# Gate stage of a hybrid encoder layer: ScalarE's sigmoid moved ahead of a weight split, two loads moved to an earlier turn

**Profile.** The page is one execution under the profiler, slowest core; times in us unless marked ns, Lnnn a source line. Parts: engine busy times, 40 slices in busy tenths (PEclk is TensorE's granted clock), DMA queues, the critical chain, the costliest instruction groups (busy, mean ns, idle before and its releaser), DMA issues.

```text
span 3143.8 us, 48188 instructions
## 1 busy us (share of the span) xinstructions
PE 2867.9 (91%) x15143; PEld 2415.2 (77%) x15143; DVE 2253.3 (72%) x4052; ACT 1419.4 (45%) x2746; POOL 660.4 (21%) x396
## 2 busy tenths in 40 slices
PE   4777779998998868999999999989999999999997
PEld 3666666564654457999889889879999999999996
DVE  5976515663763577889999989867676777777676
ACT  3432134442212396456666666734444444444443
POOL 3103015320210002433333333421111111111110
PEclk9988999999999999999999999999999999999998
DMA  6527632211333327765766666599777777777773
GB/s 249 192 107 297 234 127 81 80 55 54 112 119 130 121 108 262 225 200 180 235 223 214 203 227 235 168 372 327 274 279 271 282 273 279 272 282 275 273 278 118
DMA packets 227748, 651.70 MB, mean 207 GB/s; under 512 B 15328, under 2 KB 132448, under 8 KB 202464
## 3 DMA queue, kind: packets, MB, share of 16 engines
q1 hardware_dynamic: 188960, 447.47, 41.2%
q0 software_dynamic: 19200, 136.32, 12.1%
q10 hardware_dynamic: 19520, 67.11, 5.5%
HBM read 591.60 MB, written 59.24 MB: 207 GB/s over the span
## 4 chain that ended last, share of the span: by engine, by line
PE 48%; issue 24%; DVE 10%; POOL 8%; DMA 4%; DVEq 3%; ACT 2%; SPq 1%; PEld 0%; PEldq 0%; POOLq 0%; ACTq 0%
PE ps L810 33%; POOL v_lo L1949 8%; PE ps L522 6%; PE ps L537 4%; DVE arena L1411 3%; DMA gate_in<-gate_scratch 1%; DMA arena<-in_weights 1%; DMA ring<-in_weights 1%; PE ps L711 1%; PE ps L593 1%; PE ps L515 1%; PE ps L784 1%; DVEq L1551 1%; DVE small L1529 1%; DVE small L1527 1%
## 5 line engine op out<-in xcount | busy, mean ns | idle before, releaser
L810 PE MATMUL ps<-h_b,u_hi 128*128 128x384 f32 x2048 | 525.5, 337 | 10.7 <-DVE u_lo L1687 10.7
L810 PE MATMUL ps<-v_hi,c_hi 128*128 128x512 f32 x1280 | 502.1, 392 | 4.3 <-POOL v_lo L1949 4.1
L810 PE MATMUL ps<-v_lo,c_hi 128*128 128x512 f32 x1280 | 501.8, 392 | 0.0
L810 PE MATMUL ps<-v_hi,c_lo 128*128 128x512 f32 x1280 | 500.7, 391 | 0.0
L1949 POOL TENSOR_TENSOR v_lo<-raw_v,v_hi 128x1024 fp32r<-128x1024 f32 x128 | 318.7, 2490 | 677.0 <-ACT v_hi L1156 677.0
L810 PEld LDWEIGHTS ps<-h_b,u_hi 128*128 128x128 f32 x2048 | 375.7, 189 | 21.5 <-issue 7.0
L810 PE MATMUL ps<-h_a,u_hi 128*128 128x256 f32 x2048 | 384.4, 288 | 6.6 <-DVE u_lo L1687 6.6
L1167 ACT CAST c_hi<-coef 128x256 fp32r<-128x256 f32 (+1 forms) x256 | 117.8, 460 | 588.9 <-PE ps L810 320.3
L810 PE MATMUL ps<-h_b,u_lo 128*128 128x384 f32 x1024 | 345.4, 337 | 0.0
L537 PE MATMUL ps<-n_hi,w_hi 128*128 128x256 f32 (+1 forms) x704 | 265.6, 377 | 71.1 <-DVE arena L1621 26.3
L810 PEld LDWEIGHTS ps<-h_a,u_hi 128*128 128x128 f32 x2048 | 322.0, 193 | 10.3 <-DVE u_lo L1687 7.2
(11 more groups left out here) (187 smaller groups left out, 5169.0 us busy)
## 6 DMA issues: line engine op xcount, KB each, us to landing
raw_u<-in_table SPq DMA_DIRECT2D x256, 512.0 KB, 5.3
raw_v<-in_table SPq DMA_DIRECT2D x256, 512.0 KB, 4.1
ring<-in_weights SPq DMA_DIRECT2D x44, 2048.0 KB, 7.9
gate_scratch<-staged ACTq DMA_DIRECT2D x8, 4096.0 KB, 13.6
arena<-in_weights ACTq DMA_DIRECT2D x24, 1024.0 KB, 9.6
gate_in<-gate_scratch SPq DMA_DIRECT2D x64, 384.0 KB, 5.6
gate_in<-gate_scratch SPq DMA_DIRECT2D x64, 256.0 KB, 4.3
gate_scratch<-staged ACTq DMA_DIRECT2D x2, 3840.0 KB, 16.8
```

What stands on the lines that cost most here:

```text
L810: last = mm(out, a, b_, start=start and x == 0, stop=stop and x == len(pairs) - 1, skip_group_check=True)
```

**Timings so far.**

- time, median of 3 runs: 3143.03 us (3142.96 to 3153.05)
- the profiled execution's own time: 3145.57 us
- its span: 3143.8 us
- TensorE busy: 2867.9 us (91%)
- VectorE busy: 2253.3 us (72%)
- ScalarE busy: 1419.4 us (45%)
- GpSimd busy: 660.4 us (21%)
- mean granted clock of TensorE: 0.973 of full speed

**Computes.**

```python
mod = jax.nn.silu(c) @ w_ada[l] + b_ada[l]
sh1, sc1, gt1, sh2, sc2, gt2 = [m[:, None, :] for m in jnp.split(mod, 6, axis=-1)]
h = _rmsnorm(x, g_norm1[l]) * (1 + sc1) + sh1
proj = h @ w_in[l]
y_pool = _multiscale_pool(proj[..., :POOL_DIM], pool_w[l], pool_scale[l]) @ w_pool_out[l]
y_att = _diff_attention(proj[..., POOL_DIM:], cos, sin, lam, g_sub[l], lam_init) @ w_att_out[l]
gates = jax.nn.sigmoid(h @ w_gate[l] + b_gate[l])
g_pool, g_att = jnp.split(gates, N_BRANCHES, axis=-1)
x = x + gt1 * ((g_pool * y_pool + g_att * y_att) @ w_out[l])
h2 = _rmsnorm(x, g_norm2[l]) * (1 + sc2) + sh2
x = x + gt2 * _peer(h2, w_peer_q[l], peer_keys[l], peer_u[l], peer_v[l])
return _rmsnorm(x, g_final)
```

**Change tried.** ScalarE no longer makes the third tile's `w_hi` before the first sigmoid: `gate_weights(2)` moves into the loop, behind the sigmoid of tile 0, so that each tile's sigmoid stands ahead of the weights two tiles on. In group 0 (`two` is 1 there alone) the first two calls of `load_later` move from the start of the stage into the last turn of the attention, behind the first transposed copy (`turned_out(0)`) and ahead of the second.

```diff
@@ -1045,6 +1045,8 @@
                         mix_out(3)
                         if two:
                             turned_out(0)
+                            for c in range(2):
+                                load_later(c)
                     if do_att and not two:
                         turned_out(1)
                         expo(2)
@@ -1087,11 +1089,6 @@
                         act.wait_ge(gate_done, 2 * KC * g + 2 * c + m - 1)
                         split_weights(m, b + 9 + c, m)
 
-                gate_weights(2)
-                if g == 0:
-                    for c in range(2):
-                        load_later(c)
-
                 for c in range(KC):
                     act.wait_ge(z_done, 8 * g + c + 1)
                     if c >= 2:
@@ -1100,7 +1097,7 @@
                         last = A(expd[:, c % 2, m, 0:S], ps[:, zbanks[c % 2][m], 0:S], ACT.Sigmoid,
                                  bias=par[:, V_BGATE + 8 * m + c:V_BGATE + 8 * m + c + 1])
                     last.then_inc(sig_done, 1)
-                    if 3 <= c + 2 < KC:
+                    if c + 2 < KC:
                         gate_weights(c + 2)
                     if g == 0 and 1 <= c < KC - 1:
                         load_later(c + 1)
```

**Predicted.** The prediction took the gate stage's path to run through VectorE's branches, with TensorE busiest over the whole span. About 9 us from group 0 and 9.5 us from group 1 made 18.5 us, hence 3124.5 us, range 3115 to 3133.

**Effect.** About level: a run takes 0.35% less time than it did.

| | before | after |
|---|---|---|
| median | 3145.21 us (7 runs, 3142.80 to 3153.05) | 3136.01 us (7 runs, 3132.46 to 3137.45) |
| span of the profiled execution | 3143.8 us | 3135.6 us |
| last row sum of group 0, from the start of the first transposed copy | 129.8 us | 122.8 us |
| group 1: third weight unit's first cast | 785.97 us | 779.62 us |
| group 1: end of the gate stage | 925.61 us | 915.61 us |

The ratio after to before, taken over all runs, is 0.9965 (95% interval 0.9954 to 0.9975; the two medians alone give 0.9971), which is 8 to 14 us: faster, but by less than 0.5%, and outside the forecast range of 3115 to 3133 us.

A forecast was written before the change was run, and what follows sets the result against it.

The forecast's parts named there:

- the second group's term: Group 1's gate stage: first sigmoid could start at 778.25 instead of 787.98 us, 9.7 us, counted as 9.5 us.
- VectorE's searches follow without a gap: Group 1's gate stage: VectorE's searches follow the earlier sigmoid directly, so 9.5 of 9.7 us count.
- The first group was to give 9 us: Group 0's gate stage: 14 us of wait, 9.5 us after the loads' cost, about 9 us after the third tile's load.
- The wait taken away: Group 0's first sigmoid could start near 238.9 us, when its product is done, instead of at 252.95: 14 us.
- The loads in their new turn: Group 0: two load pairs behind the first transposed copy stall ScalarE's queue again, though less, estimated at 4.5 us.
- From there VectorE sets the pace: Group 0, after the first sigmoid's gain: VectorE paces the rest, and about 9 us of gain remains.
- all but half a microsecond: Group 0: VectorE should find the third tile's load nearly as early; half a microsecond is taken off.
- The way to the other side: Group 0 gains nothing, group 1 only half: about 3138 us; any result within 0.5% had chance 0.29.

**Why the prediction was wrong.**

The change made the kernel faster, by about 9 us between the medians (8 to 14 us by the interval of the ratio), where 18.5 us were forecast: 9 us from the gate stage of the first group (group 0) and 9.5 us from that of the second (group 1). In the traces the first group gave 7.0 us and the second 3.7 us. The main cause of the miss is the second group's term, put at 2.6 times what it measured, because TensorE held that stage as tightly as VectorE did. In absolute times the second group's stage ends 10.0 us earlier, of which 6.35 us were already there when its third weight unit landed; the spans of the two traces differ by 8.2 us, within what single executions vary.

**The second group was to give 9.5 us and gave 3.7 us.** The prediction saw that the first sigmoid had stood behind the casts of the weights two tiles on, and that VectorE's chain of branches and searches could start as much earlier as the sigmoid. That happened: the sigmoid there started at 771.58 us instead of 789.27, 17.7 us earlier, 11.3 us of it its own. The forecast had 9.7 us for this, since it took the start of the table load in front (787.98) for the sigmoid's. The step that failed is "VectorE's searches follow without a gap", that is, that VectorE alone set the pace and every microsecond of its early start would arrive at the end. ScalarE's timeline of the kernel before shows what it overlooked; each sigmoid waits for TensorE:

```profile
816.05 1.26 ACT L1100 ACTIVATE arena<-ps,par 128x512 f32<-128x512 f32 x2 [9.26 <-PE ps L522]
...
922.02 1.26 ACT L1100 ACTIVATE arena<-ps,par 128x512 f32<-128x512 f32 x2 [19.93 <-PE ps L522]
```

These are five tiles, 21.2 us each. The tile's gate products take 10.9 us and its branch products 10.3 us, back to back. VectorE needed 43.0, 41.5 and 36.2 us for two tiles (branches at 790.69, 833.69, 875.14 and 911.34 us), TensorE 42.4 us. VectorE came in late, caught up, and the two chains met at the end: the last sigmoid started at 922.02 us and took 1.26 us, and VectorE's last branch started at 923.50 us, right behind a search. The chain of waits of the kernel before names only VectorE, which came last:

```profile
789.27 1.27 ACT arena L1100 x2
790.69 0.69 DVE arena L1618
...
922.74 0.69 DVE sel L1393
923.50 0.69 DVE arena L1618
```

With VectorE 11 us ahead, TensorE is the limit at once; the first and the last sigmoid of the changed kernel:

```profile
771.58 1.26 ACT L1097 ACTIVATE arena<-ps,par 128x512 f32<-128x512 f32 x2 [11.81 <-PE ps L522]
...
912.21 1.26 ACT L1097 ACTIVATE arena<-ps,par 128x512 f32<-128x512 f32 x2 [19.93 <-PE ps L522]
```

What TensorE gained is its restart on the stage's third tile. Before, it waited 7.9 us for the first branch; now it waits 4.7 us for the weight residue (what GpSimd subtracts to get `w_lo`), which comes as late as ever, since it hangs on the weight unit's landing:

```profile
PE ps L537 <- DVE arena L1621: 7.9, 1, 7.9
```

```profile
PE ps L537 <- POOL w_lo L1881: 4.7, 1, 4.7
```

The runs show the same. With the new order in the second group alone the kernel took 0.9984 of its time before (0.9975 to 0.9993); VectorE started 11.3 us earlier against the third weight unit's first cast and the stage ended 3.7 us earlier, so TensorE had held it. With 10.3 us of TensorE's work there left out, the kernel before did not end the stage earlier at all (928.38 against 925.61 us), so VectorE had held it too; the changed kernel ended it 9.7 us earlier.

**The first group was to give 9 us and gave 7.0 us.** Three sizes stand behind this.

- The wait taken away was put at 14 us. It was 15.5 us: counted from the first transposed copy of the last head, the sigmoid started at +31.2 us before and at +15.7 us with the four loads issued behind the last head instead. The forecast counted to 252.95 us, which is the start of the table load of 1.28 us; that load left the path too.
- The loads in their new turn were to cost 4.5 us. They cost 5.7 us (+21.4 against +15.7). The stall itself was sized well, 4.16 us of issuing. Of it 3.1 us reached ScalarE's square for the last head, which TensorE needs, and the other 2.6 us arose on TensorE behind that. TensorE had been busy 4.62 of 8 us, and its granted clock from 231 to 239 us was 0.63, a mixture of its levels of 1.2 and 2.4 GHz; it was 1.00 from 228 to 239 us in the kernel before. The Trainium skill, "TensorE: Matmul & The Clock Gate", section "The HAM clock gate", describes a TensorE that runs at 1.2 GHz when it has been idle and at 2.4 GHz once kept busy; these windows agree. That the two errors nearly cancel is luck: the sigmoid moved by 9.8 us where 9.5 us were forecast.
- "From there VectorE sets the pace" took VectorE's own work as unchanged and kept all but half a microsecond. Of 9.8 us at the first sigmoid 7.0 us are left at the last row sum, the end of what VectorE adds up for the modulation in this stage. The missing 2.8 us are in VectorE's busy time: from the first branch to the last row sum it was busy 87.1 us before and 91.4 us after, while its waits for the modulation loads fell from 3.0 to 1.6 us (4.3 us more work, 1.4 us less waiting). GpSimd's two residues of the third tile ran ahead of the first branch (255.24 us) before, and run beside VectorE's work now:

```profile
247.61 4.64 POOL L1884 TENSOR_TENSOR w_lo<-ring,w_hi 128x1024 fp32r<-128x1024 f32 x2 [19.82 <-ACT w_hi L941]
```

```profile
253.63 5.59 POOL L1881 TENSOR_TENSOR w_lo<-ring,w_hi 128x1024 fp32r<-128x1024 f32 x2 [22.43 <-ACT w_hi L941]
```

Two small additions beside them took 1.92 and 1.86 us in the changed kernel, where the same ones take 0.16 and 0.42 us alone.

A second limit lies close behind. With the residues of the first group cut from 1024 to 128 columns VectorE was busy only 70.0 us, but the last row sum came just 1.2 us earlier, and its waits for the modulation loads went from 1.6 to 17.0 us. With the four loads issued behind the last head the sigmoid came another 5.7 us forward, and again only 1.2 us of it arrived; there VectorE waited 3.8 us for the second sigmoid, which stood behind casts for which the ring load came late. Each tile needs a ring load, casts behind it, and then the modulation loads behind the casts. In the changed kernel these modulation loads were issued at 264.72, 278.04, 291.16, 304.07 and 317.15 us, 13 us apart, and nearly the same 13 us apart (266.14, 279.60, 292.73, 305.05, 318.16) with the short residues. So helping VectorE alone wins little more than 1 us there.

What bounds the 13 us itself, the 4 MB that each tile brings in or the order of ring load, cast and load, was not tried. From 278 to 317 us of the changed kernel the DMA engines were busy for 0.83 of the time at 323 GB/s, so neither is ruled out.

**The way to the other side.** The prediction named, with 3138 us as the time, that the four loads hold ScalarE's queue for longer than 6 us and that the later loads, behind their weight units, pace the first group. The queue was held 4.16 us, and in the changed kernel the later loads cost VectorE 1.6 us of waiting; they are the limit that lies about 1 us behind, not the one that took the gain. For the second group it halved the gain without naming a cause. That the measured 3136 us lies nearer to that time than to the forecast is therefore luck in good part.

The moved loads on their own are worth nothing that could be measured: with them moved and the old order kept, the kernel took 0.9999 of its time before (0.9989 to 1.0009). With the order changed and the loads not moved ahead of the last head's work it took 0.9950 (0.9934 to 0.9966), against 0.9965 with both. The gain comes from the sigmoid's place.

**What to carry to other kernels.**

Before a wait on the chain is counted as a gain, find the second chain: the period of the other engine's work in the same stage, from the starts of one operation per tile, and where its last one ends. Here TensorE's chain of 21.2 us a tile and VectorE's of branches and searches ended within some tenths of a microsecond of each other, and no view of the last chain says so. An engine that starts earlier can also meet work of another engine that it had missed before: VectorE's busy time in the first group grew by 4.3 us. DMA issues put in front of a critical copy are to be priced with what they do to the engine behind it: 4.2 us of issuing became 5.7 us at the first sigmoid, 2.6 us of it on TensorE behind the wait, at a lower granted clock.

**What the runs showed of the hardware.**

- Four loads of 1 MB issued in a row on ScalarE's queue held it for 4.06 to 4.42 us with no other transfer moving; in the kernel before, beside a ring load, the first pair took 1.04 us and the second 5.24 us. A single pair mostly took 1.0 to 1.1 us, and 1.41 us at 328.31 us of the changed kernel.
- A table load on the path cost its own 1.28 us and no more: in the kernel before the cast ahead of it ended at 787.96 us, it started at 787.98 and the sigmoid at 789.27 us. The Trainium skill, "ScalarE: Activation LUTs", section "What ACT_TABLE_LOAD costs", states 1283 ns for the load, which agrees, and a drain of about 1380 ns beside it, which is not seen in this trace; the measurement decides.
- VectorE's row sum of 128x1024 elements, with both inputs in SBUF, takes 1.22 us, and 3.2 to 3.4 us where one of GpSimd's residues of 2.4 us runs beside it. With the residues cut short the mean fell from 1523 to 1246 ns. The Trainium skill, "SBUF — State Buffer", section "Who interferes with whom", says that a VectorE instruction with two SBUF inputs contends with a GpSimd instruction that reads SBUF, and calls the shared ports an exclusive lock; by that rule the wait is the residue's rest. The trace agrees: the longer row sums exceed 1.22 us by 2.0 to 2.2 us, and a residue takes 2.4 us. VectorE's timeline of the changed kernel:

```profile
262.37 1.23 DVE L1408 CUSTOM_DVE_ANT_1 arena<-arena 128x1024 f32<-128x1024 f32 x1
...
263.52 3.40 DVE L1408 CUSTOM_DVE_ANT_1 arena<-arena 128x1024 f32<-128x1024 f32 x1
```
